# Keys and values of a memory cross-attention: split products on the whole array against plain fp32 products on four column strips

## The edit

Keys and values are computed by plain fp32 matmuls from the loaded weights and one fp32 copy of the transposed memory. The high and low parts and the ring are gone, and so is the work of ScalarE and VectorE on them. Each block of 128 output channels is cut into four strips of 32: a matmul loads 128 x 32 weights, streams the same 256 memory columns, and writes 32 partitions of PSUM. For the keys, the four strips of one step take the same row of input channels; for the values, strip `s` is two rows ahead of strip `s - 1`. The first tile of the transposed memory is copied by ScalarE and the second by VectorE.

```diff
--- before.py
+++ after.py
@@ -837,12 +837,12 @@
 
     slots, width = loads.slots, loads.width
     tiles, rows, early = slots // P, width // P, loads.EARLY
-    RING = 3
+    STRIP = 32
+    strips = P // STRIP
     with ExitStack() as stack:
         s = Scope(nc, stack, "mem")
         wk_rest = s.sbuf("wk_rest", [P, rows - early, width])
-        m_hi, m_lo = s.sbuf("m_hi", [P, rows, slots], F32R), s.sbuf("m_lo", [P, rows, slots], F32R)
-        w_hi, w_lo = s.sbuf("w_hi", [P, RING, rows, P], F32R), s.sbuf("w_lo", [P, RING, rows, P], F32R)
+        m_t = s.sbuf("m_t", [P, rows, slots])
         still_stored = loads.rows_at + 4 * OutLoads.SLOTS * width
         wv = s.over("wv", [P, rows, width], F32, still_stored)
         assert nc.sbuf_base <= loads.rows_at and still_stored + 4 * rows * width <= loads.at
@@ -850,26 +850,20 @@
         t_ps = s.psum("t_ps", [P, 2, rows, P])
         z_ps = s.psum("z_ps", [P, 4, BANK])
         rest_loaded, wv_loaded = s.sem("rest_loaded"), [s.sem(f"wv_loaded{i}") for i in range(2)]
-        t_done, mh_done, ml_done, z_act, z_dve, block_done = (
-            s.sem(n) for n in ("t_done", "mh_done", "ml_done", "z_act", "z_dve", "block_done"))
-        wh_done, wl_done = ([s.sem(f"{n}{i}") for i in range(2)] for n in ("wh_done", "wl_done"))
+        t_done, mt_done, z_act, z_dve, block_done = (s.sem(n) for n in ("t_done", "mt_done", "z_act", "z_dve", "block_done"))
 
         products = [("k", n) for n in range(rows // 2)] + [("v", n) for n in range(rows // 2)]
-        blocks = [(kind, slice((2 * n + side) * P, (2 * n + side + 1) * P)) for kind, n in products for side in range(2)]
+        blocks = [(kind, (2 * n + side) * P) for kind, n in products for side in range(2)]
 
         def target(kind, n):
             return (key_t if kind == "k" else value_t)[:, 2 * n:2 * n + 2].rearrange("p r m -> p (r m)")
 
-        def cut_rows(j, part):
-
-            at = early if blocks[j][0] == "k" else rows // 2
-            return slice(at, rows) if part else slice(0, at)
-
-        def weight(j, part):
-            kind, cols = blocks[j]
+        def weight(j, r, strip):
+            kind, at = blocks[j]
+            cols = slice(at + strip * STRIP, at + (strip + 1) * STRIP)
             if kind == "v":
-                return wv[:, cut_rows(j, part), cols]
-            return wk_rest[:, :, cols] if part else loads.wk[:, :, cols]
+                return wv[:, r, cols]
+            return loads.wk[:, r, cols] if r < early else wk_rest[:, r - early, cols]
 
         with nc.Block() as block:
             @block.sync
@@ -888,58 +882,25 @@
 
             @block.scalar
             def _(act):
-                def high_w(j, part):
-                    if blocks[j][0] == "v":
-                        act.wait_ge(wv_loaded[part], 16)
-                    else:
-                        act.wait_ge(rest_loaded if part else loads.wk_loaded, 16)
-                    wait_past(act, block_done, j - RING + 1)
-                    nc.scalar.copy(w_hi[:, j % RING, cut_rows(j, part)], weight(j, part)).then_inc(wh_done[part], 1)
-
                 def take(n):
                     act.wait_ge(block_done, 2 * n + 2)
                     nc.scalar.copy(target(*products[n]), z_ps[:, n % 4]).then_inc(z_act, 1)
 
-                high_w(0, 0)
-                for n in range(tiles):
-                    act.wait_ge(t_done, n + 1)
-                    nc.scalar.copy(m_hi[:, :, n * P:(n + 1) * P], t_ps[:, n]).then_inc(mh_done, 1)
-                    if n == 0:
-                        high_w(1, 0)
-                high_w(0, 1)
-                high_w(1, 1)
-                for j in range(2, len(blocks)):
-                    if j % 4 == 0:
-                        take(j // 2 - 2)
-                    high_w(j, 0)
-                    high_w(j, 1)
-                take(len(products) - 2)
+                act.wait_ge(t_done, 1)
+                nc.scalar.copy(m_t[:, :, 0:P], t_ps[:, 0]).then_inc(mt_done, 1)
+                for n in range(0, len(products), 2):
+                    take(n)
 
             @block.vector
             def _(dve):
-                def low_w(j, part):
-                    dve.wait_ge(wh_done[part], j + 1)
-                    nc.vector.tensor_tensor(w_lo[:, j % RING, cut_rows(j, part)], weight(j, part),
-                                            as_f32(w_hi[:, j % RING, cut_rows(j, part)]), ALU.subtract).then_inc(wl_done[part], 1)
-
                 def take(n):
                     dve.wait_ge(block_done, 2 * n + 2)
                     nc.vector.tensor_copy(target(*products[n]), z_ps[:, n % 4]).then_inc(z_dve, 1)
 
-                low_w(0, 0)
-                for n in range(tiles):
-                    cols = slice(n * P, (n + 1) * P)
-                    dve.wait_ge(mh_done, n + 1)
-                    nc.vector.tensor_tensor(m_lo[:, :, cols], t_ps[:, n], as_f32(m_hi[:, :, cols]), ALU.subtract).then_inc(ml_done, 1)
-                low_w(1, 0)
-                low_w(0, 1)
-                low_w(1, 1)
-                for j in range(2, len(blocks)):
-                    if j % 4 == 2 and j > 2:
-                        take(j // 2 - 2)
-                    low_w(j, 0)
-                    low_w(j, 1)
-                take(len(products) - 1)
+                dve.wait_ge(t_done, 2)
+                nc.vector.tensor_copy(m_t[:, :, P:2 * P], t_ps[:, 1]).then_inc(mt_done, 1)
+                for n in range(1, len(products), 2):
+                    take(n)
 
             @block.tensor
             def _(pe):
@@ -948,18 +909,22 @@
                     for r in range(rows):
                         last = nc.tensor.transpose(t_ps[:, n, r], loads.ms[:, n, r * P:(r + 1) * P], ident)
                     last.then_inc(t_done, 1)
-                pe.wait_ge(ml_done, tiles)
+                pe.wait_ge(mt_done, 2)
+                pe.wait_ge(loads.wk_loaded, 16)
                 for j in range(len(blocks)):
                     n, side = j // 2, j % 2
                     if n >= 4 and side == 0:
                         pe.wait_ge(z_act if n % 2 == 0 else z_dve, n // 2 - 1)
-                    for r in range(rows):
-                        if r == cut_rows(j, 0).start:
-                            pe.wait_ge(wl_done[0], j + 1)
-                        if r == cut_rows(j, 1).start:
-                            pe.wait_ge(wl_done[1], j + 1)
-                        last = split_product(nc.tensor, z_ps[:, n % 4, side * slots:(side + 1) * slots], w_hi[:, j % RING, r], w_lo[:, j % RING, r],
-                                             m_hi[:, r], m_lo[:, r], r == 0, r == rows - 1)
+                    if j == rows:
+                        for i in range(2):
+                            pe.wait_ge(wv_loaded[i], 16)
+                    for at in range(rows):
+                        if j == 0 and at == early:
+                            pe.wait_ge(rest_loaded, 16)
+                        for strip in range(strips):
+                            r = (at + 2 * strip) % rows if blocks[j][0] == "v" else at
+                            last = nc.tensor.matmul(z_ps[strip * STRIP:(strip + 1) * STRIP, n % 4, side * slots:(side + 1) * slots],
+                                                    weight(j, r, strip), m_t[:, r], start=at == 0, stop=at == rows - 1)
                     last.then_inc(block_done, 1)
 
 
```

## The program it belongs to

```python
D_MODEL, SEQ, MEM_LEN, X_HEADS = 1024, 2048, 256, 4

def memory_cross_attention(h, m, w_q, w_k, w_v, w_o):
    ...
    k = (m @ w_k).reshape(B, M, X_HEADS, X_HEAD_DIM)
    v = (m @ w_v).reshape(B, M, X_HEADS, X_HEAD_DIM)
    ...

h = rmsnorm(x, norm_cross[l])
m = rmsnorm(mem, norm_mem[l])
x = x + memory_cross_attention(h, m, w_xq[l], w_xk[l], w_xv[l], w_xo[l])
```

## Baseline

| what | value |
|---|---|
| time, median of 3 runs | 2630.97 us (2629.95 to 2631.86) |
| span of the profiled execution | 2629.0 us |
| PE busy | 2508.5 us (95%) |
| DVE busy | 1500.7 us (57%) |
| ACT busy | 1294.4 us (49%) |
| products of the stage, first to last start | 1140.8 to 1188.5 us |

### Its profile

One profiled execution on the slowest core, in us unless ns is written; L12 is line 12 of the kernel. 1 busy time (PEld: TensorE's weight loads), 2 busy tenths in 40 slices (PEclk: granted clock), 3 DMA queues, 4 the chain that ended last, 5 costly groups with the idle time before them and its releaser, 6 DMA issues. The chain is left out here.

```text
span 2629.0 us, 44804 instructions
## 1 busy us (share of the span) xinstructions
PE 2508.5 (95%) x14473; PEld 2045.6 (78%) x14475; DVE 1500.7 (57%) x1971; ACT 1294.4 (49%) x2307; POOL 588.7 (22%) x646
## 2 busy tenths in 40 slices
PE   9999999999999999999999999799999999999992
PEld 7888888666666678887888888678877788888882
DVE  5221343698888874443433333666988755556654
ACT  5221211698998951133322222346877745555653
POOL 0000011477777720000000000012222211111112
PEclk9999999999999999999999999899999999999996
DMA  7433231304201023333223222348999866676858
GB/s 264 158 131 128 84 132 62 101 24 159 69 23 46 2 106 116 112 153 107 89 93 107 100 99 97 136 165 297 384 383 363 304 201 198 220 268 209 291 180 302
DMA packets 146480, 424.69 MB, mean 162 GB/s; under 512 B 22603, under 2 KB 31307, under 8 KB 145329
## 3 DMA queue, kind: packets, MB, share of 16 engines
q1 hardware_dynamic: 131952, 387.93, 40.1%
q0 software_dynamic: 14400, 35.05, 5.5%
HBM read 339.65 MB, written 100.66 MB: 167 GB/s over the span
## 5 line engine op out<-in xcount | busy, mean ns | idle before, releaser
L685 POOL TENSOR_TENSOR stick_weight<-stick_weight,stick_left 128x512 f32<-128x512 f32 (+3 forms) x320 | 328.3, 1040 | 126.1 <-DVE stick_left L817 121.6
L1888 DVE TENSOR_TENSOR moe_w_lo<-moe_w_lo_raw,moe_w_hi (+1 forms) x256 | 298.9, 1219 | 62.9 <-ACT moe_w_hi L1884 35.8
L1884 ACT CAST moe_w_hi<-moe_w_lo_raw (+1 forms) x256 | 256.4, 1052 | 49.2 <-DMA moe_w_lo_raw<-in_w 38.7
L817 DVE TENSOR_TENSOR_SCAN stick_left<-stick_z_ps,stick_left,stick_any_row 128x512 f32<-128x512 f32 x192 | 240.1, 1274 | 35.4 <-ACT stick_z_ps L780 35.0
L778 ACT ACTIVATE stick_weight<-stick_z_ps 128x512 f32<-128x512 f32 (+3 forms) x320 | 173.6, 543 | 32.5 <-PE stick_z_ps L727 21.0
L740 PE MATMUL stick_t_ps<-all_ident,stick_weight 128*128 128x128 f32 x1088 | 165.3, 281 | 18.9 <-DVE stick_weight_t L825 9.2
L780 ACT ACTIVATE stick_z_ps<-stick_z_ps 128x512 f32<-128x512 f32 (+3 forms) x320 | 165.7, 518 | 10.2
L740 PEld LDWEIGHTS stick_t_ps<-all_ident,stick_weight 128*128 128x128 f32 x1088 | 115.9, 141 | 69.9 <-issue 45.4
L75 PE MATMUL exp_g_ps<-moe_w_hi,exp_x_hi 128*128 x376 | 151.2, 402 | 10.8 <-DVE exp_x_lo L2418 10.5
L75 PE MATMUL proj_z_ps<-proj_w_hi,proj_h_hi 128*128 128x512 f32 x384 | 151.9, 396 | 2.5 <-DVE proj_h_lo L403 2.5
L2442 DVE TENSOR_TENSOR moe_w_lo<-moe_w_lo_raw,moe_w_hi 128x1024 f32 (+1 forms) x128 | 148.0, 1218 | 8.6 <-ACT moe_w_hi L2398 8.2
(11 more groups left out here) (318 smaller groups left out, 5811.0 us busy)
## 6 DMA issues: line engine op xcount, KB each, us to landing
moe_w_lo_raw<-in_w SPq DMA_DIRECT2D x384, 512.0 KB
proj_w_lo_raw<-in_w_in SPq DMA_DIRECT2D x40, 256.0 KB, 6.2
proj_xs<-in_x SPq DMA_DIRECT2D x16, 512.0 KB, 4.5
qt_scratch<-proj_qk_out SPq DMA_DIRECT2D x16, 512.0 KB, 2.8
kt_scratch<-proj_qk_out SPq DMA_DIRECT2D x16, 512.0 KB, 2.8
mix_q<-qt_scratch SPq DMA_DIRECT2D x16, 512.0 KB
mix_out_xs<-in_x SPq DMA_DIRECT2D x16, 512.0 KB, 4.5
x_scratch<-mix_out_xs SPq DMA_DIRECT2D x16, 512.0 KB, 3.0
```

Source lines behind the costliest of these rows:

```text
L685: nc.gpsimd.tensor_tensor(taken, taken, after, ALU.mult).then_inc(weight_done, 1)
L817: nc.vector.tensor_tensor_scan(row[:, c * BANK:c * BANK + keys][:, ::-1], back, any_row[:, 0:keys], start, ALU.mult, ALU.bypass).then_inc( ...
L1884: nc.scalar.copy(self.w13_hi[:, self.w13_at(e, i)], self.w13_raw[:, self.w13_at(e, i)]).then_inc(self.w13_cut, 1)
L1888: ops.tensor_tensor(self.w13_lo[:, self.w13_at(e, i)], self.w13_raw[:, self.w13_at(e, i)], as_f32(self.w13_hi[:, self.w13_at(e, i)]), ALU. ...
```

## A guess before measuring

TensorE was taken to bound the memory stage: from 1142.4 us, 123 groups take 26.6 us, plus 1 us for the clock, moving its end from 1188.8 to 1170.0. So 2631 - 18.8 = 2612 us, range 2607 to 2623.

## On the chip

New time over old: 1.0026, so close to no change.

The changed kernel takes 2638.23 us (2636.36 to 2639.02, 8 runs) against 2631.81 us (2629.82 to 2632.41, 8 runs) for the kernel before: 6.4 us slower by the medians. The ratio of the runs is 1.0026, with a 95% interval of 1.0016 to 1.0035. The profiled execution has a span of 2637.1 us.

What follows compares the result with a forecast made beforehand.

Steps and rivals of the forecast that it cites:

- TensorE bounds the stage, and what it needs more or less moves the end one for one: Memory stage, 1140.80 to 1188.60 us: TensorE busy 47.77 of 47.80 us, so its savings should move the end one for one.
- 512 products, each taken to cost 216 ns on the whole array and so 54 ns on four strips, 27.6 us in all: Memory stage: 512 plain fp32 products replace 384 split ones, taken as 128 groups of four at 216 ns, 27.6 us.
- Four strips run at once: Memory stage: four strips need one load and product every 54 ns, the pace seen with two halves in the attention stage.
- strips run only two at a time, 2639 us: Memory stage, rival: strips share the moving operand's feed; 512 products at 108 ns take 55.3 us, 2639 us; slower given 0.18.
- An earlier start, partly lost in the wait for the last key weights: Memory stage start: five rows can run from 1139 us; the rest of the key weights come about 1142.4.
- The value weights were in early enough: Memory stage: value weights, queued behind the key weights, should be in before they are needed at about 1155 us.
- 1 us for a low granted clock after the idle time: Memory stage: 1 us added for a low clock after idle time, as 0.67 was granted from 1140 to 1145.

## Afterwards

### Why the prediction was wrong

The main cause: the stage is bound by TensorE, and a plain fp32 product costs it more than the three split products that it replaces. For 128 weight columns, 128 input channels and 256 memory columns, plain fp32 is two instructions of 216 ns, 432 ns in all, and three fp32r products are 3 x 120 = 360 ns. Over the 16 x 8 of them this is 55.3 against 46.1 us, 9.2 us more. With the plain fp32 products put on the whole array and no strips at all, the kernel took 2638.57 us, with strips 2638.23 us, before 2631.81 us: the fp32 products carry all of the loss, and the strips neither add nor save anything that these times show. Smaller gains at the start and in the clock bring the 9.2 us down to the 6.4 us measured.

The Trainium skill bears on this in "FP8 and Floating Point Precision", TensorE Precision Notes: "True FP32: 4 passes through PE array (H*H + H*L + L*H + L*L)". The trace agrees with a cost of four passes: 432 ns for 256 columns is 1.69 ns per column, four times 0.42 ns, the time of one cycle at the 2.4 GHz level. The split products of the kernel before are three of these four terms, written out by hand. Each takes 120 ns where a fourth of the plain product takes 108 ns, so going without the fourth term saves 72 ns of 432 and not 108.

**TensorE bounds the stage, and what it needs more or less moves the end one for one.** Right. TensorE was busy for 47.77 of 47.80 us before. The stage grew by 6.8 us in the traces and the kernel by 6.4 us in the medians, although VectorE and ScalarE lost nearly all of their work in it (21.92 and 18.88 us busy before in 47.8 us, 2.08 and 2.35 us after in 56.5 us).

**512 products, each taken to cost 216 ns on the whole array and so 54 ns on four strips, 27.6 us in all.** This is the step that failed. The count of products came from the program and the pace from the trace, and the two count different things: "x16 in 3.62 us" in the trace of the next stage are eight plain fp32 products of the program. The term should have been 1024 instructions at 54 ns, 55.3 us, 27.7 us more than forecast. Adding these 27.7 us to the 2612 us forecast gives 2640 us, against 2638.23 us measured. The check was at hand: in the kernel before, the line of the plain fp32 products has 128 matmuls in the trace where its loops make 64, while the line of the split products has 128 in both.

**Four strips run at once.** Right, and without loss. The attention stage, from which this was read, has the same doubling, sixteen instructions for eight products, but here instructions were compared with instructions, and it cancels. With the eight rows of each strip issued in a row, instructions on one strip followed each other every 215 ns; with the strips alternating, every 54 ns, a quarter. But this gain only buys back what the cutting cost. By the forecast's own pace, 128 uncut products of 216 ns take 27.6 us too, so the strips were never a source of the gain it expected. All 128 columns of the array were in use before, so four strips of 32 do in 4 x 54 = 216 ns what one instruction on the whole array does in 216 ns. The Trainium skill says in "TensorEngine Tiling (Array Packing)", The Problem, that the full array is underused when, among others, the free dimension of the left operand is small (64 or less); here it is 128, and the equal times with and without strips agree with that.

**The way to a slower kernel that the prediction named: strips run only two at a time, 2639 us.** The number came out by luck, for its mechanism did not. It doubled the time of the stage by halving the overlap, where the overlap was full and the product itself was twice as long. Had it been so, plain fp32 on the whole array would have taken 27.6 us in the stage and the kernel about 2611 us; it took 2638.57 us. Nor is it a limit on the number of instructions: with each product streaming half of the columns, the same loads and products followed each other every 27 ns.

**An earlier start, partly lost in the wait for the last key weights.** Right in kind. From transposes to first product 4.96 us became 3.26 us, 1.7 us saved. The wait for the weights was 0.78 us. The forecast amounts to 2.3 us (1139 to 1142.4, less five groups of 216 ns); it came out shorter since the first five rows took twice as long as I had them. The value weights were in early enough, as forecast: the second half landed at 1152.1 (queued at 1135.2, 16.9 us to landing), and the first product that reads them starts at 1166.1.

**1 us for a low granted clock after the idle time.** Missed. Before, the idle 3.03 us in front of the products were followed by a clock of 0.67 from 1140 to 1145, and by the pace (383 steps of 120 ns are 46.0 us, and from the first start to the last it took 47.7 us) this cost about 1.7 us. After, 1.32 and 0.78 us idle went ahead and the stage ran at 1.00. So this became a second small gain instead of a loss. With the strips issued in turn, 4.70 us idle went ahead and 0.66 was granted from 1140 to 1150. A longer idle time goes with the lower clock in these three, but it doesn't settle it alone: in the next stage the same 1.53 and 0.88 us of idle time went with 1.00 in the kernel before and with 0.72 in the changed one.

The stage in sum, from the traces: 9.2 us more for the products, 1.7 us less in front of them, 1.7 us less for the clock, 1.0 us more for the wait and the longer way of the last product through the pipeline, together 6.8 us.

In the profiled execution the first 4.5 us of the next stage ran at a granted clock of 0.72 where the kernel before had 1.00, and the sixteen fp32 instructions there took 4.49 us instead of 3.62 us. From the first transposes of that stage to its first split product it is 66.1 us, against 64.4 us in the kernel before. Plain fp32 on the whole array and the strips with half of the memory columns also show 66.1 us, the strips issued in turn 64.4 us. Each kernel was profiled once, so whether the changed kernel pays these 1.7 us each time is open, and so is their cause.

### What to carry to other kernels

Before a pace from the trace is multiplied by a count from the program, compare the count of the trace with the loops of the same line: a plain fp32 product appears here as two instructions and costs 432 ns for 256 columns, against 120 ns for one fp32r product, so three split products (360 ns) were cheaper in a stage that TensorE bounds and where the other engines had the time to do the splitting. Cutting a product that already fills the array into column strips gained nothing here, and even to lose nothing it needed neighbours in the queue to be on different strips (54 ns against 165 ns on average). When a rival explanation hits the measured time, it still needs a run that would come out differently if it were true.

### What the runs showed of the hardware

- The overlap between strips reaches only a little way past a run on one strip. With 16 instructions in a row on each strip, about four overlapped with the next strip's, and the mean pace was 165 ns instead of 54 ns. Within that reach the starts in the trace are out of the program's order: the next strip's first instruction started at 1160.10, the old strip's last at 1160.74.
- Loads of 128 x 32 weights with products of 128 columns went through at 27 ns for one load and one product.
- At that pace two gaps of 1.79 and 2.53 us appeared that the profile puts down to issue, in windows where the DMA share was 1.03 and 0.40. At 54 ns each, in the changed kernel, there was no such gap, with a DMA share of 1.03 as well. That the engine ran out of fetched instructions is a guess from this, and not tested.
